# Conditioning product split between the opening stage and attention; first expert weights loaded before the router

## The edit

The conditioning stage streams 8 blocks in place of 24 and yields `sh1` and `sc1`. The other 64 columns of 128 are computed inside the attention stage, one after every seventh key chunk, from float32 tiles of 128 columns in two buffers loaded through the SP queue; both operands are float32 there. The result goes to columns 136 to 199 of a PSUM bank that attention already uses. The first three expert blocks (w1, w3, w2 of expert 0) are issued before the first LayerNorm statistics that follow the mix projection.

```diff
--- before.py
+++ after.py
@@ -255,13 +255,14 @@
             return [(lambda s: s[:, 0:kc, 0:ncols],
                      w_ap[:, c0:c0 + ncols].rearrange("(c p) n -> p c n", p=128))]
 
+        csf = sb(top, "csf", [128, 16], F32); b_csf = Buf()
+        S.op("act", lambda e: e.activation(out=csf[:], in_=V("c", 0, 16), func=AF.Silu), reads=[b_vecs], writes=[b_csf])
         with ExitStack() as st:
             csb = sb(st, "csb", [128, 16], BF16); b_csb = Buf()
-            pmod = ps(st, "pmod", [128, 96]); b_pmod = Buf()
-            S.op("act", lambda e: e.activation(out=csb[:], in_=V("c", 0, 16), func=AF.Silu),
-                 reads=[b_vecs], writes=[b_csb])
-            ws = WStream([colblock(w_cond, i * 512) for i in range(24)], nslots=4, lookahead=2)
-            for i in range(24):
+            pmod = ps(st, "pmod", [128, 32]); b_pmod = Buf()
+            S.op("dve", lambda e: e.tensor_copy(out=csb[:], in_=csf[:]), reads=[b_csf], writes=[b_csb])
+            ws = WStream([colblock(w_cond, i * 512) for i in range(8)], nslots=4, lookahead=2)
+            for i in range(8):
                 slot, bslot = ws.get(i)
                 for cc in range(4):
                     q = i * 4 + cc
@@ -269,11 +270,10 @@
                         S.op("pe", lambda e: e.matmul(pmod[:, q:q + 1], lhsT=slot[:, k, cc * 128:(cc + 1) * 128],
                                                       rhs=csb[:, k:k + 1], start=(k == 0), stop=(k == 15)),
                              reads=[bslot, b_csb], writes=[b_pmod])
-            S.op("dve", lambda e: e.tensor_tensor(out=modT[:], in0=pmod[:], in1=V("bcond", 0, 96), op=ALU.add),
+            S.op("dve", lambda e: e.tensor_tensor(out=modT[:, 0:32], in0=pmod[:, 0:32], in1=V("bcond", 0, 32), op=ALU.add),
                  reads=[b_pmod, b_vecs], writes=[b_modT])
-            S.op("dve", lambda e: e.tensor_scalar(out=opm[:], in0=modT[:], scalar1=1.0, scalar2=None, op0=ALU.add),
+            S.op("dve", lambda e: e.tensor_scalar(out=opm[:, 0:32], in0=modT[:, 0:32], scalar1=1.0, scalar2=None, op0=ALU.add),
                  reads=[b_modT], writes=[b_opm])
-            dump("modT", modT[:], [128, 96], reads=[b_modT])
             S.barrier()
         if stage <= 0:
             finish()
@@ -802,6 +802,37 @@
                     S.op("act", lambda e: e.activation(out=aug[0:16, rnd * 256:(rnd + 1) * 256], in_=tp[0:16, :],
                                                        func=AF.Identity), reads=[b_tp], writes=[b_aug])
 
+            wcs = [(sb(st, f"wcs{i}", [128, 16, 128], F32), Buf()) for i in range(2)]
+            pmod2 = misc[:, 136:200]; b_pmod2 = Buf()
+            mstate = {"issued": 0, "done": 0, "tick": 0}
+
+            def mod_issue():
+                bi = mstate["issued"]
+                if bi >= 64:
+                    return
+                wt, b_wt = wcs[bi % 2]
+                c0 = 4096 + bi * 128
+                S.dma("sp", wt[:, :, :], w_cond[:, c0:c0 + 128].rearrange("(c p) n -> p c n", p=128), writes=[b_wt])
+                mstate["issued"] += 1
+
+            def mod_compute():
+                bi = mstate["done"]
+                if bi >= mstate["issued"]:
+                    return
+                wt, b_wt = wcs[bi % 2]
+                for k in range(16):
+                    S.op("pe", lambda e: e.matmul(pmod2[:, bi:bi + 1], lhsT=wt[:, k, :], rhs=csf[:, k:k + 1],
+                                                  start=(k == 0), stop=(k == 15)), reads=[b_wt, b_csf], writes=[b_pmod2])
+                mstate["done"] += 1
+
+            def mod_tick():
+                mstate["tick"] += 1
+                if mstate["tick"] % 7 == 0:
+                    mod_compute()
+                    mod_issue()
+
+            mod_issue()
+            mod_issue()
             load_kv(0)
             part_A(0); part_B(0); part_D(0)
             for h in range(NH):
@@ -853,6 +884,7 @@
                         S.op("pe", lambda e: e.matmul(Dn[:, :], lhsT=onesb[:, :], rhs=pt[:, :], start=(idx == 0), stop=last),
                              reads=[b_onesb, b_pt], writes=[b_Dn])
                         gidx += 1
+                        mod_tick()
                         if h + 1 < NH:
                             if gidx == 3:
                                 part_A(h + 1)
@@ -865,6 +897,14 @@
                     S.op("dve", lambda e: e.reciprocal(out=rD[:, :], in_=rD[:, :]), reads=[b_rD], writes=[b_rD])
                     S.op("dve", lambda e: e.tensor_tensor(out=attnT[:, h, hs], in0=Ob[:, :], in1=rD[:, :], op=ALU.mult),
                          reads=[b_Ob, b_rD], writes=[b_attnT[h]])
+            while mstate["done"] < 64:
+                mod_compute()
+                mod_issue()
+            S.op("dve", lambda e: e.tensor_tensor(out=modT[:, 32:96], in0=pmod2, in1=V("bcond", 32, 96), op=ALU.add),
+                 reads=[b_pmod2, b_vecs], writes=[b_modT])
+            S.op("dve", lambda e: e.tensor_scalar(out=opm[:, 32:96], in0=modT[:, 32:96], scalar1=1.0, scalar2=None,
+                                                  op0=ALU.add), reads=[b_modT], writes=[b_opm])
+            dump("modT", modT[:], [128, 96], reads=[b_modT])
             dump("attnT", attnT[:, :, :], [128, NH, NT], BF16, reads=b_attnT)
             S.barrier()
         if stage <= 3:
@@ -976,6 +1016,14 @@
                         S.op("dve", lambda e: e.scalar_tensor_tensor(out=bg(dch, half), in0=xb[:, :], scalar=float(ALPHA),
                                                                      in1=tg[:, :], op0=ALU.mult, op1=ALU.add),
                              reads=[b_xb, b_tg], writes=[b_big[dch]])
+            moe_blocks = []
+            for e_ in range(NEXP):
+                moe_blocks.append(colblock(w1[e_], 0))
+                moe_blocks.append(colblock(w3[e_], 0))
+                moe_blocks.append([(lambda s: s[:].rearrange("p (f a) b -> p f (a b)", f=4),
+                                    w2[e_].rearrange("(f p) d -> p f d", p=128))])
+            ws_moe = WStream(moe_blocks, nslots=4, lookahead=1)
+            ws_moe.get(1)
             ln_stats(bg, lambda c: b_big[c], 16, onesD, b_onesD, meanb, rstdb, b_stat, sqr, mp, b_mp, ep, b_ep, msq, b_msq)
             for c in range(16):
                 for half in range(2):
@@ -1096,13 +1144,7 @@
             ggs = [(sb(st, f"gg{i}", [128, 512], F32), Buf()) for i in range(2)]
             hb = [(ps(pst, f"hb{i}", [128, 512]), Buf()) for i in range(4)]
             yb = [(ps(pst, f"yb{i}", [128, 512]), Buf()) for i in range(3)]
-            blocks = []
-            for e_ in range(NEXP):
-                blocks.append(colblock(w1[e_], 0))
-                blocks.append(colblock(w3[e_], 0))
-                blocks.append([(lambda s: s[:].rearrange("p (f a) b -> p f (a b)", f=4),
-                                w2[e_].rearrange("(f p) d -> p f d", p=128))])
-            ws = WStream(blocks, nslots=4, lookahead=1)
+            ws = ws_moe
             nh = 0
             ny = 0
             for e_ in range(NEXP):
```

## The computation

```python
mod = silu(c) @ w_cond + b_cond                 # c: (2, 2048), w_cond: (2048, 12288)
sh1, sc1, gt1, sh2, sc2, gt2 = split(mod, 6)
u = layer_norm(x) * (1 + sc1) + sh1
z = u @ w_in                                    # GLU pair | q | k | v | two gates
y_conv = conformer_conv(...)                    # GLU, depthwise width 31, LN, silu, projection
y_attn = moba_attention(rope(q), rope(k), v) @ w_attn_out   # 8 heads, top-3 blocks of 256 keys
merged = sigmoid(g_conv) * y_conv + sigmoid(g_attn) * y_attn
x = layer_norm(ALPHA * x + (1 + gt1) * (merged @ w_mix_out)) * g_ln1 + b_ln1
u2 = layer_norm(x) * (1 + sc2) + sh2
f = hier_moe(u2, ...)                           # 32 SwiGLU experts of width 512, gated
x = layer_norm(ALPHA * x + (1 + gt2) * f) * g_ln2 + b_ln2
```

## Where the time went without the edit

| | before |
|---|---|
| time, median of 2 runs | 7450.5 us (7433.61 to 7467.4) |
| the profiled execution's own time | 7041.1 us |
| span of the profiled execution, slowest core | 7040.0 us |
| spans of the 8 cores | 6974.6 to 7040.0 us |
| mean granted TensorE clock of the cores | 0.864 to 0.872 of full speed |
| TensorE matmul busy | 5210.0 us (74%) |
| VectorE busy | 2030.5 us (29%) |
| ScalarE busy | 1198.1 us (17%) |
| HBM read | 698.65 MB |

### Profiler output for the unedited kernel

The page is one execution under the profiler, slowest core; times in us unless marked ns, Lnnn a source line. Parts: engine busy times, 40 slices in busy tenths (PEclk is TensorE's granted clock), DMA queues, the critical chain, the costliest instruction groups (busy, mean ns, idle before and its releaser), DMA issues.

```text
span 7040.0 us, 65081 instructions; the slowest of 8 cores (6974.6 to 7040.0 us)
## 1 busy us (share of the span) xinstructions
PE 5210.0 (74%) x23272; PEld 2217.6 (31%) x23272; DVE 2030.5 (29%) x3488; ACT 1198.1 (17%) x2035; POOL 349.2 (5%) x353
## 2 busy tenths in 40 slices
PE   1135655587548788868784379999999999999964
PEld 1112222233212122223341334444444444444422
DVE  0033333321121111111114413344443333333343
ACT  0032233211223333310023110000000000000013
POOL 0011111110000000000000000000000000000000
PEclk9987877798767767789897589999999999999987
DMA  9941111140010101042421054555544544444421
GB/s 147 140 95 44 50 44 44 44 68 7 0 37 22 27 12 24 1 70 39 77 56 50 0 94 78 83 86 85 86 78 83 85 79 78 78 78 78 78 64 57
DMA packets 329498, 430.27 MB, mean 61 GB/s; under 512 B 39216, under 2 KB 289584, under 8 KB 322784
## 3 DMA queue, kind: packets, MB, share of 16 engines
q0 software_dynamic: 260544, 306.26, 28.5%
q1 hardware_dynamic: 68640, 119.85, 5.2%
HBM read 698.65 MB, written 33.69 MB: 104 GB/s over the span
## 4 chain that ended last, share of the span: by engine, by line
PE 68%; DVE 10%; DMA 8%; ACT 5%; issue 4%; another core or an unknown queue 3%; POOL 1%; DVEq 0%; SPq 0%; ACTq 0%; POOLq 0%
PE p_yb L1142 13%; PE p_hb L1126 13%; PE p_hb L1122 13%; PE p_kvb L567 3%; PE p_Ob L851 3%; PE p_R L826 3%; PE p_Dn L853 2%; PE p_R L824 2%; PE p_cbk L678 2%; DMA s_ring<-w_conv_out 2%; PE p_tb L965 2%; PE p_mb L903 1%; PE p_mb L899 1%; DMA s_ring<-w_cond 1%
## 5 line engine op out<-in xcount | busy, mean ns | idle before, releaser
L1122 PE MATMUL p_hb<-s_mu,s_ring 128*128 128x512 bf16 x4096 | 927.5, 379 | 22.9 <-DMA s_ring<-w 22.9
L1126 PE MATMUL p_hb<-s_mu,s_ring 128*128 128x512 bf16 x4096 | 928.4, 380 | 6.6 <-DMA s_ring<-w 6.6
L1142 PE MATMUL p_yb<-s_gT,s_ring 128*128 128x512 bf16 x4096 | 889.2, 379 | 55.9 <-DVE s_gT L1135 55.9
L1149 DVE TENSOR_TENSOR s_big<-s_big,p_yb 128x512 f32<-128x512 f32 x992 | 680.8, 687 | 212.2 <-PE p_yb L1142 162.2
L1133 DVE TENSOR_TENSOR s_gg<-s_s,p_hb 128x512 f32<-128x512 f32 x256 | 176.0, 688 | 1472.3 <-PE p_hb L1126 1460.8
L1131 ACT ACTIVATE s_s<-p_hb 128x512 f32<-128x512 f32 x256 | 152.8, 597 | 2499.8 <-PE p_hb L1122 2499.8
L1142 PEld LDWEIGHTS p_yb<-s_gT,s_ring 128*128 128x128 bf16 x4096 | 398.6, 98 | 546.5 <-issue 70.8
L1122 PEld LDWEIGHTS p_hb<-s_mu,s_ring 128*128 128x128 bf16 x4096 | 401.1, 98 | 507.5 <-issue 25.4
L1126 PEld LDWEIGHTS p_hb<-s_mu,s_ring 128*128 128x128 bf16 x4096 | 401.4, 98 | 492.0 <-issue 10.4
L836 ACT ACTIVATE s_PT<-p_R 128x512 bf16<-128x512 f32 x480 | 282.1, 595 | 425.1 <-PE p_R L826 419.8
L851 PE MATMUL p_Ob<-s_PT,s_ring 128*128 128x512 bf16 x480 | 239.3, 499 | 115.3 <-ACT s_PT L836 57.8
(11 more groups left out here) (228 smaller groups left out, 4474.1 us busy)
## 6 DMA issues: line engine op xcount, KB each, us to landing
s_ring<-w POOLq DMA_DIRECT2D x96, 2048.0 KB, 19.2
s_ring<-w_cond POOLq DMA_DIRECT2D x24, 2048.0 KB, 56.7
s_ring<-w_in POOLq DMA_DIRECT2D x14, 2048.0 KB, 24.6
s_xt<-x_ctx SPq DMA_DIRECT2D x24, 1024.0 KB, 5.2
s_gb<-gate_d SPq DMA_DIRECT2D x32, 512.0 KB, 7.4
Kt_d<-s_ktsb SPq DMA_DIRECT2D x64, 128.0 KB, 1.9
V_d<-s_vsb SPq DMA_DIRECT2D x32, 256.0 KB, 2.0
s_xt<-x_own SPq DMA_DIRECT2D x8, 1024.0 KB, 5.1
```

What stands on the lines that cost most here:

```text
L1122: S.op("pe", lambda e: e.matmul(h1b[:, :], lhsT=w1s[:, k, fc * 128:(fc + 1) * 128], rhs=mu[:, k, hs], start=(k == 0), stop=(k == 15)), rea ...
L1126: S.op("pe", lambda e: e.matmul(h3b[:, :], lhsT=w3s[:, k, fc * 128:(fc + 1) * 128], rhs=mu[:, k, hs], start=(k == 0), stop=(k == 15)), rea ...
L1142: S.op("pe", lambda e: e.matmul(ybk[:, :], lhsT=w2s[:, fc, dc * 128:(dc + 1) * 128], rhs=gT[:, fc, hs], start=(fc == 0), stop=(fc == 3)), ...
L1149: S.op("dve", lambda e: e.tensor_tensor(out=bg(dc, half), in0=bg(dc, half), in1=ybk[:, :], op=ALU.add), reads=[b_ybk, b_big[dc]], writes=[ ...
```

## Measured

The edit cost 2.6% of the run time.

The changed kernel is slower: the ratio to the kernel before is 1.0257, with a 95% interval of 1.0198 to 1.0315; whether it is slower by over 2% the interval leaves just open. The medians over all executions were 7465.55 us (11) and 7317.49 us (10). What is left is 7246 to 7268 us after and 7048 to 7109 us before. The profiled executions took 7254.9 and 7041.1 us.

A forecast was written before the change was run, and what follows sets the result against it. It took transfers to bound the opening stage and TensorE to bound attention. Its sum was 7450 - 263 (opening and early weights) + 350 (blocks) + 70 (slowed matmuls) = 7607 us, slower by 2.1%, range 7400 to 7760 us.

The forecast's parts named there:

- upper case: In attention, the clock at the low level (1.2 GHz) throughout: the kernel would take near 7730 us.
- Opening stage: TensorE waits only for w_cond there; sixteen of 24 blocks leave, 15.0 us each, 240 us gone, all on the path.
- Early expert weights: Loading the first expert's weights early removes the 22.9 us that L1122 waits.
- Cost of a block: In attention, 64 float32 blocks cost between 225 and 440 us; expected about 5.5 us a block, 350 us.
- Clock: In attention, one-column blocks may count as little as idling; more time at the low level, 70 us for attention's own matmuls.
- Hiding: In attention, little of the blocks' 225 to 440 us hides, as TensorE works in order.
- Transfers: The blocks' transfers, 1 MB in fourteen chunks, should keep up on the SP queue.
- 350 + 70: Added in attention: 350 us for the moved blocks and 70 us for attention's own matmuls slowed down.

## Looking back

### Why the prediction was right

The main cause of the measured loss is that two thirds of the conditioning product were moved from a stage in which TensorE waited for transfers into attention, where everything waits for TensorE, in a form that makes it long: float32 against one column. Each of the 64 moved columns of 128 is a block of 16 such products. The blocks occupy TensorE for 381 us, and they hold its clock down, which costs attention's own matmuls another 143 us; the opening stage gives back only 228 us. With the blocks in bf16 and nothing else changed they took 37 us, the clock stayed near that of before (0.71 and 0.73), and the kernel took 6901 us in place of 7246 to 7268 us.

The prediction said slower by 2.1%, 7400 to 7760 us; measured was a ratio of 1.0257 and a median over all executions of 7465.6 us. What it got right is the sign, the cause and roughly the difference. That the median in microseconds lies in the range is in part luck: the sum starts from 7450 us, the median of two executions, where the median of ten was 7317.5 us, and the executions that the ratio rests on, 7246 to 7268 us, lie below the range. Its upper case, 7730 us with the low clock throughout, is 7450 - 263 + 440 and another 103 us for attention's own matmuls, which it takes from no row. Term by term:

- Opening stage. It counted 16 blocks of 15.0 us, 240 us, all on the path. Measured on one core: 227.8 us. Right in mechanism and nearly in size.
- Early expert weights. It counted 23 us gained. The wait did go, from 22.9 to 3.0 us for another transfer, but in the kernel before with this part of the change alone the waits of the mix stage for its input tiles (`x_own`) grew from 16.4 to 39.3 us, and the stretch from the mix to the output changed by -6.6 to +5.5 us. This step failed: it priced the wait that the transfer ends and not the transfers that it meets at its new time. Its size was too small to matter.
- Cost of a block. It bounded a block by 3.5 us at 2.4 GHz and 6.9 us at 1.2 GHz from the router's loads and the float32 transposes, and took 5.5. Measured: 5.95 us on average (381.0 / 64), 6.83 us in one at 1.2 GHz, and 3.63 us in one at 2.4 GHz. Both bounds were right within 4%; the mean lay nearer the upper one, and the blocks cost 381 us where 350 us were counted.
- Clock. It expected that blocks which load weights and move one column may count as little as idling does, and gave 70 us, worked out from no row, for attention's own matmuls. The direction was right, and the size was half: 143 us. In the changed kernel the clock fell from 2.4 to 1.2 GHz at the end of one-column blocks before which TensorE had not been idle. With 128 columns in place of one the clock of attention rose from 0.59 to 0.85 and the kernel took 6956 us; put back to one column, with all else the same, it was at 0.60 and 7279 us. With bf16 blocks stretched to 3.7 us by running them eight times the clock was 0.60 as well: it was low with long one-column work of either type. With bf16 blocks of their own length, 37 us in all, it was 0.71, so the length counts as well as the form.
- Hiding. It said that little hides, since TensorE works in order. Right: 28 us of waits ahead of the output matmuls were filled.
- Transfers. It said that the SP queue keeps up. Right: with all transfers but only one product of 16, attention took 1063 us, against 1482 us in the changed kernel and 1003 us in the kernel before.

The sum forecast 157 us more, and the core read for the stages took 251.1 us more. Of the 94 us between them, 60 us lie in attention (480 us for the 350 + 70), 13 us behind it (10.3 us gained for 23), 12 us in the opening stage, and 9.5 us in the stages between opening and attention. Of the slowest cores, which set the time, the profiled executions differ by 213.8 us (7253.8 - 7040.0), and the times by 2.57%, about 180 us, which is nearer the forecast; against the two later executions of the kernel before (7041.5 and 7043.1 us) it is about 3%.

The bf16 form is cheap also for its loads. At 1.2 GHz one-column bf16 products start 29 ns apart (128 in 3.70 us) and float32 ones 427 ns apart (16 in 6.83 us), 15 times as long for the same weights; at 2.4 GHz a float32 block took 3.63 us, 227 ns a product. The moving side is not what takes the time: at 2.4 GHz a float32 block took 3.63 us with one column and 3.73 us with 128. The Trainium skill, "TensorE: Matmul & The Clock Gate", section "Weight-path perf modes — Fast Weight Load (FWL) and DoubleRow", says that the fast weight load is on for 128 weights of a type other than FP32. By that rule the float32 blocks lose it; the trace agrees in so far as the float32 ones are the slow ones, and no run here shows that this mode is the reason.

### What to carry to other kernels

Work that hides behind a transfer in one stage costs its full length in a stage that TensorE bounds, so price it in the form that it will have there: type, instructions a product, load or stream. A product against one column belongs in bf16 if the values allow it, since nearly all its time is weight load (3.63 us with one column, 3.73 us with 128). Where such work stands between long matmuls, its price includes the clock of what surrounds it; and an early transfer is to be checked against the waits of the stage that it moves into.

### What the runs showed of the hardware

More work made the kernel faster. With 128 equal columns in place of one the float32 blocks took 262 us in place of 381 us, the 512-column matmuls of attention went from 581 to 437 ns, and the kernel from 7246 or more to 6956 us. That is also under the 7041 to 7109 us of the kernel before, though only two executions show it (6956 and 6964 us) and the nearest of before is 1.1% above them. The clock of attention, 0.85, was above the 0.73 that attention had without any blocks: what in the wide blocks lifts it above that of a kernel with no blocks was not tried.

A TensorE that the profile shows as fully busy, 4.00 of 4.00 us in matmuls and in loads, stayed at 1.2 GHz (0.50). The Trainium skill, "TensorE: Matmul & The Clock Gate", section "Part 1: The HAM clock gate (the "warmup" mystery)", has the clock set by how busy TensorE has been. The busy share of the profile does not predict it here: with one column TensorE was busy for 0.88 of attention (1310 of 1482 us) at a clock of 0.60, with 128 columns for 0.83 of it (955 of 1145 us) at 0.85. The measurement decides: the clock is to be read from its own column, not from the busy time. Columns alone do not explain the clock either: in the kernel before, on core 2, TensorE was busy with 512-column matmuls for all of the 27 us from 2,640 to 2,667 us of its span, and the clock stood at 0.50. What brings the high level back is left open.
